# A 512-wide matmul for both input parts in the MLP and second query blocks, with the first unit and the final stage reordered

### What is the reference?

```python
q = (h @ xattn_wq[i].astype(dt)).reshape(bsz, seq, XATTN_HEADS, XATTN_HEAD_DIM)
...
h = rmsnorm(x, norm_mlp_g[i])
x = x + jnp.square(jax.nn.relu(h @ mlp_w1[i].astype(dt))) @ mlp_w2[i].astype(dt)
return rmsnorm(x, norm_final_g)
```

### Which lines change?

Where the weight is stationary, the high weight part now meets both input parts in one matmul: 512 moving columns, 256 of the high part and 256 of the low part, which land in the two halves of one bank. The low weight part times the high input part is added to the first half, as before. The two halves of the bank are then summed: ScalarE copies the second half out, DVE adds it to the first, and ScalarE applies the ReLU in SBUF. A unit is now 512 rows by 256 columns instead of 256 by 512, and a block has two such halves of two units each. At the start the first unit goes by inner tile before token half, and the third burst of warm-up matmuls is left out. At the end the last steps are reordered over the engines, half of the gain multiplications moves to GpSimd, and the stores are cut differently.

```diff
+    def cols_first(self, blk, src, xin, ready):
+
+        x = self.k.x[xin]
+        u, hi, lo = self.next_unit(src(0))
+        self.pair = [self.hold(blk, t) for t in range(2)]
+        for j in range(2):
+            for t in range(2):
+                self.wait_ge(*self.at(*ready(t, j)))
+                keys = [("w", u)] if (j, t) == (1, 1) else []
+                self.product(u, x, j, t, hi[:, j], lo[:, j], self.pair[t], j == 0, False, *keys)
 
...
-    def cols_turned(self, blk, src, k0, g, xin, ready):
-
+    def cols_joined(self, blk, src, k, xin, ready):
 
         x = self.k.x[xin]
-        if k0 == 0:
-            self.pair = [self.hold(blk, p) for p in range(2)]
-        for i in range(g):
-            u, hi, lo = self.next_unit(src(k0 + i))
-            for j in range(2):
-                kt = 2 * (k0 + i) + j
-                for t in range(2):
-                    self.wait_ge(*self.at(*ready(t, kt)))
-                self.wait_ge(*self.at("lo", u))
-                for f in range(4):
-                    o, c = self.pair[f // 2][:, f % 2 * T:(f % 2 + 1) * T], slice(f * P, (f + 1) * P)
-                    self.do.matmul(o, hi[:, j, c], x[:, 0, kt, :], start=(kt == 0 and f % 2 == 0), stop=False)
-                    self.do.matmul(o, hi[:, j, c], x[:, 1, kt, :], start=False, stop=False)
-                    m = self.do.matmul(o, lo[:, j, c], x[:, 0, kt, :], start=False, stop=(kt == 7 and f % 2 == 1))
-                    keys = [("w", u)] if (j, f) == (1, 3) else []
-                    if kt == 7 and f % 2:
-                        keys.append((blk, f // 2))
-                    if keys:
-                        m.then_inc(*self.up("mm", *keys))
-        if k0 + g == 4:
-            for p in range(2):
-                self.let((blk, p), "am", blk, p)
+        if k == 0:
+            self.pair = [self.hold(blk, f) for f in range(2)]
+        u, hi, lo = self.next_unit(src(k), 4)
+        self.wait_ge(*self.at("lo", u))
+        for j in range(4):
+            kt = 4 * k + j
+            for t in range(2):
+                self.wait_ge(*self.at(*ready(t, kt)))
+            for f in range(2):
+                b, c = self.pair[f], slice(f * P, (f + 1) * P)
+                self.do.matmul(b.rearrange("p (l n) -> p l n", l=2), hi[:, j, c], x[:, :, kt, :], start=(kt == 0), stop=False)
+                m = self.do.matmul(b[:, 0:T], lo[:, j, c], x[:, 0, kt, :], start=False, stop=(kt == 7))
+                keys = [("w", u)] if (j, f) == (3, 1) else []
+                if kt == 7:
+                    keys.append((*blk, f))
+                if keys:
+                    m.then_inc(*self.up("mm", *keys))
+        if k:
+            for f in range(2):
+                self.let((blk, f), "dm", *blk, f)
...
-    def xa_queries(self):
-
-        for b in range(2):
-            self.wait_ge(*self.at("mm", "xq1", b))
-            self.fresh("xqT1")
-            self.do.mul(self.s2("xqT1")[:, b, :], self.ps("xq1", b), 1.0 / 16.0).then_inc(
-                *self.up("am", ("xt", "q", 1, b), ("xq1", b)))
+    def xa_queries(self, p):
+
+        for f in range(2):
+            self.wait_ge(*self.at("mm", "xq1", p, f))
+            self.fresh("xqc")
+            self.do.mul(self.s("xqc")[:, (2 * p + f) * T:(2 * p + f + 1) * T], self.ps(("xq1", p), f)[:, T:2 * T],
+                        1.0 / 16.0).then_inc(*self.up("am", ("xqc", p, f)))
...
+    def up_sum(self, b, q):
+        for f in range(2):
+            self.wait_ge(*self.at("mm", "up", b, q, f))
+            self.fresh(f"mc{b}")
+            self.do.copy(self.s(f"mc{b}")[:, (2 * q + f) * T:(2 * q + f + 1) * T],
+                         self.ps(("up", b, q), f)[:, T:2 * T]).then_inc(*self.up("am", ("upc", b, q, f)))
+
+    def up_relu(self, b, q):
+        v = self.s2(f"m{b}")[:, q, :]
+        self.wait_ge(*self.at("dm", "up", b, q, 1))
+        self.do.activation(v, v, ACT.Relu).then_inc(*self.up("am", (("up", b), q)))
...
     def finish_squares(self, t, j):
         self.wait_ge(*self.at("rx", "x", "end", t, j))
-        self.fresh(f"f{t}")
-        self.do.activation(self.s2(f"f{t}")[:, j, :], self.k.X[:, t, j * 512:(j + 1) * 512], ACT.Square,
+        self.fresh("fj")
+        self.do.activation(self.s2("fj")[:, j, :], self.k.X[:, t, j * 512:(j + 1) * 512], ACT.Square, scale=D ** -0.5,
                            accum_out=self.small(f"fs{t}{j}", 1)).then_inc(*self.up("sq", ("end", t, j)))
 
     def finish_out(self, t):
         self.wait_ge(*self.at("rs", "end", t))
-        self.wait_ge(*self.at("rx", "h", "end", t, 1))
-        o = self.s2(f"f{t}")[:, 1, :]
-        self.do.mul(o, o, self.small(f"fr{t}", 1)).then_inc(*self.up("am", ("end", t)))
-        self.wait_ge(*self.at("am", "end", t))
-        self.do.dma_start(self.k.out[0, t * P:(t + 1) * P, 512:1024], o).then_inc(*self.up("ld_out1", (t,)))
+        self.wait_ge(*self.at(*GAINED[t, 1], "end", t, 1))
+        for i, c in enumerate(CUTS[t][1]):
+            o = self.s(f"f{t}")[:, c]
+            self.do.mul(o, o, self.small(f"fr{t}", 1)).then_inc(*self.up("am", ("end", t, i)))
+        for i, c in enumerate(CUTS[t][1]):
+            self.wait_ge(*self.at("am", "end", t, i))
+            self.do.dma_start(self.k.out[0, t * P:(t + 1) * P, c], self.s(f"f{t}")[:, c]).then_inc(*self.up("ld_out1", (t, i)))
...
+    def up_sum(self, b, q):
+        for f in range(2):
+            c = slice((2 * q + f) * T, (2 * q + f + 1) * T)
+            self.wait_ge(*self.at("am", "upc", b, q, f))
+            self.fresh(f"m{b}")
+            self.do.tensor_tensor(self.s(f"m{b}")[:, c], self.ps(("up", b, q), f)[:, 0:T], self.s(f"mc{b}")[:, c],
+                                  ALU.add).then_inc(*self.up("dm", ("up", b, q, f)))
...
+    def finish_sum(self, t):
+        self.wait_ge(*self.at("sq", "end", t, 0))
+        self.do.tensor_scalar(self.small(f"fm{t}", 1), self.small(f"fs{t}0", 1), EPS, None,
+                              ALU.add).then_inc(*self.up("ss", ("end", t)))
+
+    def finish_gain(self, t, j):
+        c = slice(j * 512, (j + 1) * 512)
+        self.wait_ge(*self.at("ld_g_final", 0))
+        self.wait_ge(*self.at("rx", "x", "end", t, j))
+        self.fresh(f"f{t}")
+        self.do.tensor_tensor(self.s(f"f{t}")[:, c], self.k.X[:, t, c], self.s("g_final")[:, c],
+                              ALU.mult).then_inc(*self.up("rx", ("h", "end", t, j)))
+
+    def finish_out(self, t):
+        self.wait_ge(*self.at("rs", "end", t))
         for j in range(2):
-            self.wait_ge(*self.at("sq", "end", t, j))
-        self.do.scalar_tensor_tensor(self.small(f"fm{t}", 1), a, D * EPS, b, ALU.add, ALU.add).then_inc(*self.up("ss", ("end", t)))
-        for j in range(2):
-            c = slice(j * 512, (j + 1) * 512)
-            self.wait_ge(*self.at("ld_g_final", 0))
-            self.do.scalar_tensor_tensor(self.s(f"f{t}")[:, c], self.k.X[:, t, c], D ** 0.5, self.s("g_final")[:, c],
-                                         ALU.mult, ALU.mult).then_inc(*self.up("rx", ("h", "end", t, j)))
-
-    def finish_out(self, t):
-        o = self.s2(f"f{t}")[:, 0, :]
-        self.wait_ge(*self.at("rs", "end", t))
-        self.wait_ge(*self.at("rx", "h", "end", t, 0))
-        self.do.tensor_scalar(o, o, self.small(f"fr{t}", 1), None, ALU.mult).then_inc(*self.up("rx", ("end", t)))
+            self.wait_ge(*self.at(*GAINED[t, j], "end", t, j))
+        for i, c in enumerate(CUTS[t][0]):
+            o = self.s(f"f{t}")[:, c]
+            self.do.tensor_scalar(o, o, self.small(f"fr{t}", 1), None, ALU.mult).then_inc(*self.up("rx", ("end", t, i)))
...
+    def finish_gain_slow(self, t, j):
+        c = slice(j * 512, (j + 1) * 512)
+        self.wait_ge(*self.at("ld_g_final", 0))
+        self.wait_ge(*self.at("rx", "x", "end", t, j))
+        self.fresh(f"f{t}")
+        self.do.tensor_tensor(self.s(f"f{t}")[:, c], self.k.X[:, t, c], self.s("g_final")[:, c],
+                              ALU.mult).then_inc(*self.up("pm", ("h", "end", t, j)))
 
     def finish_factor(self, t):
         self.wait_ge(*self.at("ss", "end", t))
-        self.do.tensor_tensor(self.small(f"fr{t}", 1), self.small(f"fm{t}", 1), self.small("neg", 32)[:, 0:1],
+        self.wait_ge(*self.at("sq", "end", t, 1))
+        m = self.small(f"fm{t}", 1)
+        self.do.tensor_tensor(m, m, self.small(f"fs{t}1", 1), ALU.add).then_inc(*self.up("pm", ("end", t)))
+        self.wait_ge(*self.at("pm", "end", t))
+        self.do.tensor_tensor(self.small(f"fr{t}", 1), m, self.small("neg", 32)[:, 0:1],
                               ALU.pow).then_inc(*self.up("rs", ("end", t)))
...
+CUTS = (((slice(0, 640),), (slice(640, 1024),)),
+        ((slice(0, 320), slice(320, 640)), (slice(640, 832), slice(832, 1024))))
+GAINED = {(0, 0): ("rx", "h"), (0, 1): ("pm", "h"), (1, 0): ("pm", "h"), (1, 1): ("rx", "h")}
...
+def at_half(w, c):
+    return lambda i: w[i * 512:(i + 1) * 512, c:c + 256].rearrange("(a p) n -> p a n", p=P)
...
     E.warm(4)
     E.first_half(1)
```

(161 more changed lines are left out.)

2 lines of the change are left out of this document (removed).

### Where does the old version spend its time?

One profiled execution on the slowest core, in us unless ns is written; L12 is line 12 of the kernel. 1 busy time (PEld: TensorE's weight loads), 2 busy tenths in 40 slices (PEclk: granted clock), 3 DMA queues, 4 the chain that ended last, 5 costly groups with the idle time before them and its releaser, 6 DMA issues.

```text
span 1253.7 us, 17922 instructions
## 1 busy us (share of the span) xinstructions
PE 1244.9 (99%) x7330; PEld 1047.0 (84%) x7330; DVE 800.8 (64%) x1083; ACT 683.7 (55%) x1015; POOL 129.6 (10%) x115
## 2 busy tenths in 40 slices
PE   9999999999999999999999999999999999999997
PEld 8888888888888888888888887888888898899896
DVE  5657755566788556665567888846876755654544
ACT  6665644443778645444447756546855363644543
POOL 1130000000221200000000322000320000201001
PEclk9999999999999999999999999999999999999999
DMA  8745466855444647655546534333456543565551
GB/s 294 226 161 183 146 226 201 266 186 168 147 164 158 218 153 256 196 180 177 180 140 199 183 122 147 110 103 102 144 205 224 183 150 119 187 203 181 187 199 52
DMA packets 119218, 220.21 MB, mean 176 GB/s; under 512 B 8304, under 2 KB 54128, under 8 KB 119136
## 3 DMA queue, kind: packets, MB, share of 16 engines
q1 hardware_dynamic: 115024, 205.81, 50.3%
q0 software_dynamic: 2672, 10.20, 2.4%
q10 hardware_dynamic: 1440, 3.05, 0.6%
HBM read 215.88 MB, written 3.15 MB: 175 GB/s over the span
## 4 chain that ended last, share of the span: by engine, by line
PE 97%; DMA 1%; ACT 1%; DVE 1%; issue 0%; ACTq 0%; DVEq 0%
PE ps L400 26%; PE ps L402 26%; PE ps L401 25%; PE ps L492 2%; PE ps L493 2%; PE ps L491 2%; PE ps L809 1%; PE ps L417 1%; PE ps L666 1%; PE ps L797 1%; PE ps L1059 1%; PE ps L1044 1%; PE ps L768 0%; DMA ar<-in_mem 0%; PE ps L596 0%; PE ps L757 0%
## 5 line engine op out<-in xcount | busy, mean ns | idle before, releaser
L1587 DVE TENSOR_TENSOR spl<-raw,spl 128x1024 fp32r<-128x1024 f32 x387 | 474.9, 1248 | 164.4 <-ACT spl L1092 163.4
L1092 ACT CAST spl<-raw 128x1024 fp32r<-128x1024 f32 x387 | 400.0, 1050 | 203.8 <-PE ps L402 102.5
L400 PE MATMUL ps<-spl,xs 128*128 128x512 f32 x928 | 371.3, 400 | 0.0
L402 PE MATMUL ps<-spl,xs 128*128 128x512 f32 x928 | 362.2, 390 | 0.0
L401 PE MATMUL ps<-spl,xs 128*128 128x512 f32 x928 | 361.4, 389 | 0.0
L402 PEld LDWEIGHTS ps<-spl,xs 128*128 128x128 f32 x928 | 174.2, 188 | 37.3
L400 PEld LDWEIGHTS ps<-spl,xs 128*128 128x128 f32 x928 | 174.4, 188 | 35.7 <-issue 1.5
L401 PEld LDWEIGHTS ps<-spl,xs 128*128 128x128 f32 x928 | 174.6, 188 | 34.2 <-issue 0.5
L400 PE MATMUL ps<-spl,ys 128*128 128x512 f32 x496 | 198.3, 400 | 0.1
L402 PE MATMUL ps<-spl,ys 128*128 128x512 f32 x496 | 193.6, 390 | 0.0
L401 PE MATMUL ps<-spl,ys 128*128 128x512 f32 x496 | 193.2, 389 | 0.0
(11 more groups left out here) (325 smaller groups left out, 1210.9 us busy)
## 6 DMA issues: line engine op xcount, KB each, us to landing
raw<-in_w_in SPq DMA_DIRECT2D x112, 512.0 KB, 3.7
raw<-in_w_gate_up SPq DMA_DIRECT2D x176, 256.0 KB, 4.1
raw<-in_mlp_w SPq DMA_DIRECT2D x64, 512.0 KB, 4.2
raw<-in_w_down SPq DMA_DIRECT2D x44, 512.0 KB, 4.3
raw<-in_w_out SPq DMA_DIRECT2D x24, 512.0 KB, 4.2
raw<-in_xattn_wk SPq DMA_DIRECT2D x8, 512.0 KB, 4.1
raw<-in_xattn_wv SPq DMA_DIRECT2D x8, 512.0 KB, 4.4
raw<-in_w_branch_gdn SPq DMA_DIRECT2D x8, 512.0 KB, 3.2
```

The source lines that it names most:

```text
L400: self.do.matmul(bank, xh, hi, start=start, stop=False)
L402: m = self.do.matmul(bank, xl, hi, start=False, stop=stop)
L1092: self.do.copy(self.k.spl[:, u % NH, 0, :], self.k.raw[:, u % NR, :]).then_inc(*self.up("hi", (u,)))
L1587: self.do.tensor_tensor(lo, self.k.raw[:, u % NR, :], hi.bitcast(F32), ALU.subtract).then_inc(*self.up("lo", (u,)))
```

### How long did it take before?

| | value |
|---|---|
| median of 3 runs | 1255.59 us (1255.27 to 1256.26) |
| the profiled execution, its own time | 1255.03 us |
| its span | 1253.7 us |
| TensorE matmul (PE) busy | 1244.9 us, 99% |
| TensorE weight load (PEld) busy | 1047.0 us, 84% |
| VectorE (DVE) busy | 800.8 us, 64% |
| ScalarE (ACT) busy | 683.7 us, 55% |
| GpSimd (POOL) busy | 129.6 us, 10% |
| the chain that ended last | PE 97% |
| granted clock, mean over the span | 0.999 |
| idle at PE between 7 and 40 us | 0.7 us, once, for the DMA of the memory |
| POOL, one-column operation of the factor | 0.93 us |
| ACT 128x256 (L1244), DVE 128x256 (L1767), mean | 475 ns, 421 ns |

### Did it help?

The edit hardly moved the run time (-0.25%).

| | median of 11 runs | range |
|---|---|---|
| before | 1255.90 us | 1255.27 to 1256.97 |
| after | 1252.84 us | 1252.14 to 1253.60 |

The ratio of the changed kernel to the one before is 0.9975, with a 95% interval of 0.9966 to 0.9984. That is 3.1 us less, between 2.0 and 4.3 us. The two profiled executions took 1255.03 and 1253.0 us, with spans of 1253.7 and 1251.8 us, so the traces account for 1.95 us and not for all 3.1: the profiled execution of before was faster than each of the 11 timed ones.

The account below looks back on a forecast made before the run. TensorE was taken to bound the kernel nearly everywhere, busy 1244.9 of 1253.7 us. The terms -3.4 + 0.2 - 0.7 + 0.3 summed to -3.6 us, giving 1252.0 us, range 1250.4 to 1253.4 us.

Parts of the forecast that it names:

- the joined matmul with its side work: Query and MLP blocks: -3.4 us for fewer matmuls and +0.2 us for new copies and adds, together -3.2 us.
- the two ends together: Start and end of the kernel: -0.7 us at the start and +0.3 us at the end, together -0.4 us.
- One matmul's fixed part less per group: MLP and query blocks: three 256-wide matmuls become one 512-wide and one 256-wide, 0.013 us less in 256 groups, -3.4 us.
- New copies and sums cost +0.2 us: MLP and query blocks: new copies and adds fit on engines 55% and 64% busy, TensorE waits for none, +0.2 us.
- The start, -0.7 us: Kernel start: without the last warm-up burst the first product can begin up to 0.8 us earlier, counted as -0.7 us.
- The end, +0.3 us: After the last matmul: earlier last residual (-0.3 us), against POOL one-column operations, a waiting Square and split stores; +0.3 us net.
- The rival that the evacuations, the copies and sums out of the banks, delay the weight casts (+6.4 us): Weight casts behind new evacuations: 0.4 us before TensorE in 16 halves, +6.4 us, 1258.4 us; chance of slower 0.04.

### Why the prediction held as a whole, and where its steps missed

The forecast was 1252.0 us, with 1250.4 to 1253.4 us as its range, and faster as the likely side. Measured were 1252.84 us, 3.1 us less than before. The main cause of the gain is the joined matmul, which takes one matmul and its weight load out of each of 256 groups of three: with it alone, start and end as before, the kernel took 1254.34 us against 1255.93, ratio 0.9987 (0.9979 to 0.9996). Taken apart again in the otherwise changed kernel, an MLP block goes back from 22.23 to 22.42 us, the period of before. From the end of the queries to the last matmul's end, three kernels with wide and narrow matmuls in turn took 213.85 to 213.89 us, and three without the joined matmul 215.19 to 215.22 us, whatever their start and end.

The time falls inside the range in part by luck. The forecast gave the joined matmul with its side work -3.2 us and the two ends together -0.4 us. Timed by themselves they gave -1.6 and -0.45 us. Together that is 2.0 us, and 2.0 us off the 1255.59 us from which the forecast started is 1253.6 us, above the range. Inside it the kernel came by a further 1.0 us that no trace explains.

- **One matmul's fixed part less per group, -3.4 us: right in kind, mis-sized by nearly half.** The step took the start-to-start times of uniform stretches, 0.227 us for 512 columns and 0.12 us for 256, and added them for a mixed pair: 0.347 us. In the changed kernel a wide and a narrow matmul take turns, and a pair takes 0.353 us (64 matmuls in 11.29 us), because the wide one takes 0.236 us there. The group gained 0.007 and not 0.013 us, and the `down` part behind it lost 0.04 us a block. From the end of the queries on, the gain is 1.36 us where 224 x 0.013 gave 2.9. With two wide and then two narrow matmuls the same work took 11.14 us, 0.348 us a pair, close to the 0.347 us forecast. Neither the gap between the two moving halves (11.29 us with 512 neighbouring columns) nor the bank that was just written (11.27 us with other banks and the widths still taking turns) is the cause; the turns of width are. The Trainium skill ("TensorE: Matmul & The Clock Gate", Back-to-back issue gap) says that in a stream of weight load and matmul pairs the spacing is set by both operations, and gives N / 2.4 + 2.5 ns only for the isolated gap. By that formula, as an estimate, a matmul less is worth 2.5 ns, 0.6 us in all; the trace has 0.12 and 0.227 us where it gives 0.109 and 0.216, and 7 ns a group, so here the rows decide.
- **New copies and sums cost +0.2 us: nearly right.** The profile has no idle time of TensorE in front of a joined matmul, and with the wide matmul taken apart and all the new copies kept, the period is 22.42 us, that of before. Nothing was to be paid in the MLP, and the query stage was even 0.34 us shorter than before in that kernel (16.81 against 17.15 us).
- **The start, -0.7 us: right where it happens (0.65 us), not shown to reach the end.** The third burst of warm-up matmuls went, and the step took a lead of TensorE at 9 us as a lead at 1253 us, on the ground that TensorE is busy 99% of the time. In the traced execution 0.14 us of it were left at the first joined matmul. In the second feed-forward part, near 479 us, a weight cast on ACT waits for its DMA with the gate activation behind it. The DMA was issued 0.67 us earlier than before, but the cast came 5.46 us after the issue and not 4.88 us, so it started at 476.11 us where it had started at 476.20 us. The time from that issue to the cast differed from trace to trace. With start and end changed alone it was 6.38 us, and TensorE stood 1.15 us behind the kernel before at 1016 us. With the old start and the joined matmul alone it was 5.46 us, and TensorE lost 0.5 us there though it had a lead of only 0.17 us. In a kernel that is the same program as the changed one up to the queries it was 4.89 us, and the whole lead, 0.69 us, reached 1014 us. Over the six kernels with the new start the first stationary-weight matmul fell between 1014.24 and 1016.09 us, around the 1014.94 us of before. So the lead is there, and it is smaller than the spread of what TensorE waits for behind it. The timed runs do not settle it either: both ends alone gave 0.45 us, with an interval of -0.4 to 1.9.
- **The end, +0.3 us: the right parts, and a sum of zero.** The step expected 0.3 us less from the last residual, and more than that back from one-column operations on POOL, from the squaring of the last half (Square) behind the first half's output, and from split stores. The stage stayed at 6.41 us. The last residual was taken at once and ended 0.79 us behind the last matmul, where it had ended 1.00 us behind it, 0.2 us earlier and not 0.3. The Square did stand behind the first half's store issue: it started 0.39 us after that residual ended (0.04 us before), with the issue of 0.34 us between them. But the two one-column operations on POOL took 0.36 and 0.55 us and not 0.93 each. What this left (0.26 us) went to the split scalings and issues (0.23 us), read from the traces; unsplit stores in the new order were not tried. The Trainium skill ("DMA: Bandwidth & Descriptors", Anatomy of one DMA) puts a fixed cost of about 2 us on a DMA, for the most part the receipt of the last write; it measured this for DMAs that GpSimd issues, and these stores are issued by SyncE and ScalarE. The trace agrees in size: 2.0 us from the end of the last issue to the end of the span, with whole stores and with split ones.
- **The rival that the evacuations, the copies and sums out of the banks, delay the weight casts (+6.4 us)** did not occur in the MLP, where a block took 22.42 us with all the new evacuations and the wide matmul taken apart. What TensorE did lose, near 479 us and in the query stage, it lost where a cast waited for its own weights ahead of an activation or copy that feeds TensorE, and not behind the new work.

What stays open: the parts timed by themselves explain about 2.0 us (1.6 + 0.45), as do the spans (1.95 us), and the median fell by 3.1 us with a lower bound of 2.0. The intervals of the parts are wide enough to hold the rest, and whether it is more than the spread of the stretches near 479 and 1020 us was not settled. In one of eight traces, that of the kernel with two wide and then two narrow matmuls, TensorE's granted clock also fell to half for 3.4 us in the middle of the kernel, which cost 1.6 us; how many of the timed executions had this is not known. Nor was it found what sets how long the transfer near 479 us takes (4.9 to 6.4 us from issue to cast in eight traces), nor why turns of width cost 0.006 us a pair; the runs rule out the gap in the moving operand and the bank, and show only that fewer turns cost less. What the matmul and its weight load have in the 0.007 us of a group was not taken apart.

### What carries over to other kernels?

Price a matmul from the start-to-start distance of a stretch with the same mix of widths and not as a sum of uniform stretches; where wide and narrow ones must mix, issue equal widths together. Do not count a lead won early as a gain at the end before comparing it with the spread of the waits behind it: look for an in-order engine whose wait for a DMA stands ahead of what the bottleneck needs, even if the bottleneck is 99% busy, and read it in more than one execution. Here a lead of 0.65 us met a transfer whose time differed by 1.5 us between traces. Of a reordered last stage, add up the length from the last matmul to the last issue, since what a shorter chain gives, split stores can take again.

### What did the runs show of the hardware?

- From start to start, at a granted clock of 0.999 (2.4 GHz): a 256-wide matmul takes 0.120 us in a uniform row, and 0.113 to 0.120 us, 0.117 on the mean, where wide and narrow take turns. A 512-wide one takes 0.227 us in a uniform row and 0.236 us on the mean where they take turns, in a block 0.227 us for the first and 0.233 to 0.241 us for the others. The first ten wide ones of the `down` part behind such turns still take 0.224 to 0.241 us. So what a width costs depends on what ran before it.
- Issuing two wide and then two narrow matmuls, which changes no operand and no result, took 0.2 us off each MLP block (22.23 to 22.03 us). In the whole kernel's single execution (1252.52 us against a median of 1252.84) a stretch at half clock took most of that back.
- In that execution the granted clock fell from 2.4 to 1.2 GHz for 3.4 us (850.6 to 854.0 us) though TensorE was not idle before; it had just run eight matmuls on 16 of its rows. It cost 1.6 us, more than the joined matmul gains in the MLP. It came in one of eight traces, with the same matmuls in all eight.
- The same weight transfer, issued near 470.7 us in the changed kernel and 471.1 us in the one with start and end changed alone, took 5.4 and 6.4 us, as their chains of waits have it. The 0.9 us between them is nearly a third of what the whole change gained. Two kernels whose programs are alike up to that point differed by 0.57 us from the issue to the cast (5.46 and 4.89 us).
